# Windowed attention: every second copy of the transposed probabilities moves from ScalarE to VectorE

**Profile.** One profiled execution on the slowest core, in us unless ns is written; L12 is line 12 of the kernel. 1 busy time (PEld: TensorE's weight loads), 2 busy tenths in 40 slices (PEclk: granted clock), 3 DMA queues, 4 the chain that ended last, 5 costly groups with the idle time before them and its releaser, 6 DMA issues. The chain is left out here.

```text
span 2142.7 us, 31589 instructions
## 1 busy us (share of the span) xinstructions
PE 1958.9 (91%) x10106; PEld 1638.1 (76%) x10106; DVE 1355.6 (63%) x2052; ACT 1080.1 (50%) x1533; POOL 193.2 (9%) x176
## 2 busy tenths in 40 slices
PE   7999999999998898799988899998069999999997
PEld 7877777888886777688878778886058888888885
DVE  4346543120002898799976554343989999999994
ACT  4355544221112776566656711110158888888884
POOL 3300002000000000000005000000021111111110
PEclk9999999999998999999999899998579999999998
DMA  4146578343521542011126433331379999999993
GB/s 158 37 109 179 140 191 245 115 132 116 226 73 45 166 119 73 27 40 36 33 81 222 153 117 120 118 129 65 159 267 391 396 389 401 391 402 395 401 392 92
DMA packets 210005, 393.18 MB, mean 184 GB/s; under 512 B 32616, under 2 KB 111720, under 8 KB 209264
## 3 DMA queue, kind: packets, MB, share of 16 engines
q1 hardware_dynamic: 205184, 374.98, 49.7%
q0 software_dynamic: 4752, 17.30, 3.2%
HBM read 317.21 MB, written 75.01 MB: 183 GB/s over the span
## 5 line engine op out<-in xcount | busy, mean ns | idle before, releaser
L2458 DVE TENSOR_TENSOR e_lo<-raw,e_hi 128x1024 fp32r<-128x1024 f32 x384 | 463.3, 1266 | 35.2 <-ACT e_hi L2412 33.4
L2412 ACT ACTIVATE e_hi<-raw 128x1024 fp32r<-128x1024 f32 x384 | 389.3, 1066 | 46.7 <-PE Gps L2350 17.8
L786 DVE TENSOR_TENSOR WL<-w_raw,WH 128x1024 fp32r<-128x1024 f32 (+1 forms) x52 | 61.8, 1192 | 250.1 <-ACT WH L576 250.1
L1026 PE MATMUL PB<-WL,hT_hi 128*128 128x512 f32 x448 | 174.3, 389 | 0.0
L1027 PE MATMUL PB<-WH,hT_lo 128*128 128x512 f32 x448 | 174.3, 389 | 0.0
L1025 PE MATMUL PB<-WH,hT_hi 128*128 128x512 f32 x448 | 174.3, 389 | 0.0
L671 ACT ACTIVATE p_out<-PB 128x512 f32<-128x512 f32 x64 | 38.3, 598 | 248.3 <-PE PB L1027 229.2
L957 PE MATMUL PB<-hT_hi,WH 128*128 128x512 f32 (+1 forms) x368 | 121.8, 391 | 7.3 <-ACT nstat L665 5.3
L1402 PE MATMUL PS<-kb,q 96*128 96x512 f32 x384 | 105.5, 411 | 9.7 <-ACT e L1534 8.5
L959 PE MATMUL PB<-hT_lo,WH 128*128 128x512 f32 (+1 forms) x368 | 112.7, 366 | 0.0
L961 PE MATMUL PB<-hT_hi,WL 128*128 128x512 f32 (+1 forms) x368 | 112.2, 365 | 0.0
(11 more groups left out here) (328 smaller groups left out, 4414.4 us busy)
## 6 DMA issues: line engine op xcount, KB each, us to landing
raw<-in_w_exp_gate SPq DMA_DIRECT2D x128, 512.0 KB, 5.4
raw<-in_w_exp_up SPq DMA_DIRECT2D x128, 512.0 KB, 6.6
raw<-in_w_exp_down SPq DMA_DIRECT2D x128, 512.0 KB, 5.9
w_raw<-in_w_in SPq DMA_DIRECT2D x47, 512.0 KB, 5.0
s_sig<-p_out SPq DMA_DIRECT2D x48, 256.0 KB, 2.0
msig<-s_sig SPq DMA_DIRECT2D x48, 256.0 KB, 2.8
q<-s_qa SPq DMA_DIRECT2D x32, 256.0 KB, 4.7
q<-s_qc SPq DMA_DIRECT2D x32, 256.0 KB, 3.8
```

What stands on the lines that cost most here:

```text
L1026: nc.tensor.matmul(bank, top, WL[:, w, cols], start=False, stop=False)
L2412: nc.scalar.activation(e_hi[s % SPLIT][:], raw[(KT + SLOTS * j + s) % RAW][:], ACT.Copy).then_inc(S["w_hi"], 1)
L2458: nc.vector.tensor_tensor(e_lo[s % SPLIT][:], raw[at][:], e_hi[s % SPLIT][:].bitcast(F32), ALU.subtract)\
```

**Old kernel.**

| what | us |
|---|---|
| median of three runs | 2141.3 |
| profiled execution, its own time | 2144.44 |
| its span in the trace | 2142.7 |
| TensorE busy in 1155 to 1170 (15 us), granted clock | 12.22, 0.79 |
| TensorE busy in 1170 to 1185 (15 us), granted clock | 15.00, 0.98 |
| ScalarE busy in 1170 to 1185 | 12.12 |
| VectorE busy in 1170 to 1185 | 9.00 |
| GpSimd busy in 1155 to 1170, in 1170 to 1185 | 10.09, 0.00 |
| copies of the transposed probabilities, first to last start | 1116.3 to 1206.6 |

**Task.**

```python
def window_gqa(qc, kc, vc, qk_g, sink):
    ...
    kb = band_blocks(k)     # previous, own and next block of 128 keys
    vb = band_blocks(v)
    ...
    sc = jnp.einsum('bnqgrd,bnkgd->bgrnqk', qb, kb) * (C_DIM ** -0.5)
    sc = jnp.where(mask, sc + bias, -1e30)
    m = jnp.maximum(jnp.max(sc, axis=-1, keepdims=True), sk)
    e = jnp.exp(sc - m)
    p = e / (jnp.sum(e, axis=-1, keepdims=True) + jnp.exp(sk - m))
    oc = jnp.einsum('bgrnqk,bnkgd->bnqgrd', p, vb)
```

**Change tried.** In stage C the copy of the transposed probabilities (PT in PSUM to pT in SBUF, 128 x 384 floats) of every odd head is issued on VectorE, ahead of the subtraction of its turn. ScalarE keeps the even heads. The semaphore `pt` becomes `pt0` and `pt1`, and TensorE waits on the one of its head's parity.

```diff
@@ tensor
                 def t_c(t, h):
                     pe.wait_ge(C["exp"], done(n + 1))
-                    pe.wait_ge(C["pt"], done(n - 1))
+                    pe.wait_ge(C[f"pt{h % 2}"], done(4 * t + h // 2))
...
                 def pv_c(t, h):
-                    pe.wait_ge(C["pt"], done(n + 1))
+                    pe.wait_ge(C[f"pt{h % 2}"], done(4 * t + h // 2 + 1))
@@ scalar
                 def pt_c(t, h):
+                    if h % 2:
+                        return
                     n = U_C * t + h
                     act.wait_ge(C["tr"], done(n + 1))
                     act.wait_ge(C["pv"], done(n - 1))
-                    nc.scalar.activation(pT[h % 2][:, 0:3 * WIN], PT[:, 512 * (h % 2):512 * (h % 2) + 3 * WIN], ACT.Copy).then_inc(C["pt"], 1)
+                    nc.scalar.activation(pT[0][:, 0:3 * WIN], PT[:, 0:3 * WIN], ACT.Copy).then_inc(C["pt0"], 1)
@@ vector
+                def pt_odd(t, h):
+                    if h % 2 == 0:
+                        return
+                    n = U_C * t + h
+                    dve.wait_ge(C["tr"], done(n + 1))
+                    dve.wait_ge(C["pv"], done(n - 1))
+                    nc.vector.tensor_copy(pT[1][:, 0:3 * WIN], PT[:, 512:512 + 3 * WIN]).then_inc(C["pt1"], 1)
...
-                sweep(dve, [(0, sub_c), (8, o_c)], U_C, T, peel_last=True)
+                sweep(dve, [(6, pt_odd), (0, sub_c), (8, o_c)], U_C, T, peel_last=True)
```

More of the change, by code:

```diff
@@ L1166, in attention @@
         B = sems("ab_", "q_in0 q_in1 q_in2 q_in3 v_hi v_lo s bias exp tr pt lo pv sum back o sent0 sent1")
-        C = sems("ac_", "q_in0 q_in1 q_in2 q_in3 s sub bias exp den tr pt pv o sent0 sent1 esk")
+        C = sems("ac_", "q_in0 q_in1 q_in2 q_in3 s sub bias exp den tr pt0 pt1 pv o sent0 sent1 esk")
         U_A, U_B, U_C = A_HEADS, B_HEADS, C_HEADS
@@ L1481, in _ @@
             def _(act):
-                for X, names in ((A, ("dist", "exp0", "exp1", "pt", "sq")), (B, ("exp", "pt")), (C, ("exp", "pt", "esk"))):
+                for X, names in ((A, ("dist", "exp0", "exp1", "pt", "sq")), (B, ("exp", "pt")), (C, ("exp", "pt0", "esk"))):
                     for n in names:
@@ L1575, in _ @@
                 ch = Chain(dve, L["dve"])
-                for X, names in ((A, ("sub0", "bias", "comb", "o", "var", "out")), (B, ("bias", "lo", "sum", "o")), (C, ("sub", "bias", "den", "o"))):
+                for X, names in ((A, ("sub0", "bias", "comb", "o", "var", "out")), (B, ("bias", "lo", "sum", "o")), (C, ("sub", "bias", "den", "o", "pt1"))):
                     for n in names:
```

**Predicted.** TensorE was taken to bound stage C, with VectorE's new order using up the slack: 4.2 us for three stalls plus 4 for eight groups less 0.5 gives 2141.3 + 7.7 = 2149 us, range 2141 to 2159.

**Effect.** Run time stayed within half a per cent, up by 0.37%.

The changed kernel takes 2151.55 us (median of seven runs, 2149.07 to 2154.6) where the kernel before takes 2142.34 us in the same comparison (seven runs, 2139.53 to 2145.02). The ratio is 1.0037, 95% interval 1.0026 to 1.0049: slower by 9.2 us between the medians. The profiled execution of the changed kernel has a span of 2149.8 us.

What follows compares the result with a forecast made beforehand.

Steps and rivals of the forecast that it cites:

- TensorE bounds the stage, and ScalarE's relief brings nothing: Stage C: TensorE needs 1.29 us a head; taking about 0.24 us a head of copies off ScalarE shortens nothing in steady state.
- All of the stage's delay reaches the end: Next stage's loads wait for stage C's end, so its 7.7 us delay all reaches the kernel's end.
- The path through VectorE, 3.4 us against 3.37 us of room: Stage C, each group's last head: transposes' end through VectorE and ScalarE to next transposes' start, 3.4 us; three heads leave 3.37.
- The order of VectorE's queue as the cause: Stage C: an odd head's copy stands ahead of the subtraction six heads later, which starts about 1.4 us later.
- The three stalls growing by 1.4 us each: Stage C beside GpSimd's splitting: three places where exponentials wait for the output grow by 1.4 us each, 4.2 us together.
- eight further groups stalling by 0.5 us: Stage C: some eight further groups lose 0.5 us each, 4 us together.
- ScalarE's shorter queue giving back 0.5 us at restarts: Stage C: with fewer copies queued, ScalarE gives back about 0.5 us in all at restarts after stalls.
- The other side of the forecast: Stage C: ScalarE catches up after stalls, TensorE's 5.9 us idle goes, time about 2136 us; chance of faster 0.07.

**Why the prediction was nearly right in size and partly wrong in its steps.**

**The main cause.** In stage C VectorE makes the scales and the output that the first exponential of every group of four heads waits for, and TensorE waits for that exponential three heads later. While GpSimd splits weights it stretches VectorE's small operations, and this path already runs out of slack. The change puts more on that path: a wait for the transposes and a copy, ahead of the subtraction. With GpSimd's splitting moved behind the stage, the changed kernel takes 2158.56 us and the unchanged one 2156.87: 1.7 us apart (four runs each, with overlapping ranges), where with the splitting beside the stage they are 9.2 us apart. In stage C of the traces the change costs 10.7 us (108.9 less 98.2) with GpSimd beside it and 3.5 us (90.3 less 86.8) without, so about 7 us of it come only from the overlap. These are single traces, and two of kernels that take the same time differ by 2.7 us in this stage, so the 7 us are good to about 3.

**TensorE bounds the stage, and ScalarE's relief brings nothing: right.** Without GpSimd's work beside it (1185 to 1200 us, the quiet window) ScalarE's busy time fell from 12.71 to 9.95 us, and TensorE made 126 matmuls in it instead of 129. The copies left on ScalarE wait for the transposes: 19.6 us in the changed kernel between 1125 and 1200.

**All of the stage's delay reaches the end: right.** In the traces the last output of the stage starts 8.5 us later (1217.0 instead of 1208.5) and the merge 8.7 us later; the kernel takes 9.2 us more.

**The path through VectorE, 3.4 us against 3.37 us of room: right in one group of two.** In the quiet window of the changed kernel it is 3.41 us from the end of the transposes that the copy reads (1186.90) to the start of the next ones that hang on it (1190.31), which is no more than TensorE's own pace of 1.30 us a head leaves. In the next group it is 3.58 us (1192.22 to 1195.80), and that head takes TensorE 1.48 us. The copy was estimated at 0.5 us and takes 0.556 us. A wait alone in the copy's place, and an extra copy alone without a new wait, leave the quiet pace at 130 and 129 matmuls per window; only both together, in the change, bring it to 126. That fits the estimate of 1.4 us of slack before the change: 0.95 us of waiting or 0.56 us of copying goes into it, and the sum of 1.5 us does not.

**The order of VectorE's queue as the cause: only part of it.** The prediction had the subtraction start about 1.4 us later, mostly because it stands behind the transposes. With the wait alone the kernel took 2149.53 us, 7.0 us more. But with an extra copy alone, and no new wait, it took 2151.73 us, 8.9 us more. The two do not add up: the change has both and costs 9.2 us. That anything ahead of the subtraction is enough there, because the path then waits for the moment at which a GpSimd operation ends and not for a sum of durations, fits the timelines; no run varies the added time by small steps to show it.

**The three stalls growing by 1.4 us each, and eight further groups stalling by 0.5 us: wrong in count and place.** Beside GpSimd TensorE's waits for exponentials went from three (2.09, 1.06, 2.78: 5.9 us) to five (3.26, 1.18, 2.24, 0.74, 2.15: 9.6 us). That is 3.6 us more; few and long, they lie where a small operation met one of GpSimd's. Eight further groups had no room there, as GpSimd works from 1129.7 to 1166.8 in the trace of the kernel before, some seven groups in all.

**No term for the quiet pace as such and none for the clock: missed.** Where GpSimd is idle, the lost slack shows as 0.20 us in every group of four heads, and the first output comes about 1 us later in the stage: with the splitting moved away, 3.5 us of stage in all. That leaves 7.2 of the 10.7 us for the overlap, and the longer waits are 3.6 of these. The other 3.6 us go with TensorE's granted clock. At half clock a head takes 2.45 us instead of 1.30; the changed kernel has six such heads and the kernel before three, which makes about 3.5 us. Four windows of the changed kernel from 1125 to 1185 have a granted clock of 0.90, 0.84, 0.80 and 0.77, where those of the kernel before have 1.00, 0.89, 0.79 and 0.98; with the splitting moved away the windows from 1125 to 1170 have 1.00 with and without the change. After the waits of 3.26, 2.24 and 2.15 us the transposes took 0.90 us instead of 0.50. No run has the waits without the lower clock, so the share of each is worked out from the traces and not shown by a run.

**The size was met partly by luck.** The forecast was 7.7 us more, as 4.2 for the three stalls, 4 for the eight groups and 0.5 back. The trace has about 3.6 us of waits, 3.5 that need no GpSimd, and 3.6 at half clock, together the 10.7 us of stage, and the kernel took 9.2 us more. The terms that were missing took the place of those that were too high.

**ScalarE's shorter queue giving back 0.5 us at restarts: not seen.** Nothing in the traces shows it. The other side of the forecast, that ScalarE catches up and TensorE's 5.9 us of waits vanish, failed since these waits are ScalarE waiting for VectorE (8.8 us before, 16.4 after), which fewer copies do not shorten.

**My explanation behind the prediction also fell once.** Expecting the order in VectorE's turn to be the cause, I put the copy last in the turn and expected 2141 to 2145 us. It took 2157.0 us. ScalarE's wait for the output went back to 7.2 us, but TensorE then waited 11.3 us for the copies, and it did so in the quiet window too (116 matmuls instead of 129).

**What to carry to other kernels.**

Before work moves to the engine with the most idle time, look for what else waits on that engine's queue: here VectorE was busy 9.7 of 15 us, and the one path that mattered could take 0.95 us of waiting or 0.56 us of copying but not both. An estimate of that path against the pace of the bounding engine gave 3.4 us, where 3.41 and 3.58 were measured in turn. Read the slack where the engine is disturbed, not in the quiet stretch; an extra copy that costs nothing there (129 matmuls per window with and without it) cost 8.9 us in all. And where an engine waits 0.2 us for the bounding engine before its operations, as ScalarE did before its copies, relieving it shortens nothing.

**What the runs showed of the hardware.**

A small VectorE operation with both inputs in SBUF that began while a GpSimd operation ran ended with it, within 0.1 us, in the traces of the kernel before and of the changed one. An addition on four elements a partition, 0.16 us alone, took 2.37 us in the changed kernel:

```profile
1149.99 2.37 POOL L1855 TENSOR_TENSOR mw_lo<-row_in,mw_hi 128x1024 fp32r<-128x1024 f32 x1
1150.01 2.37 DVE L1739 TENSOR_TENSOR small<-small,sk_s 128x4 f32<-128x4 f32 x1
```

Operations that read PSUM are not held up: all 32 of VectorE's copies out of PSUM took 545 to 558 ns, and its subtractions of scores in PSUM and a window in SBUF took 545 to 559 ns. The Trainium skill, page "SBUF — State Buffer", section "SBUF: two separate sides", says that VectorE operations with two SBUF inputs and GpSimd operations that read SBUF take a shared pair of ports as an exclusive lock for the whole instruction, and that the later one blocks. The rows above agree, with 2.37 us for 0.16. Three small operations of the changed kernel that began 0.03 us ahead of GpSimd's took only their 0.16 us.

What I had not expected is how much this costs the kernel before: with the splitting moved out of it, stage C went from 98.2 to 86.8 us (one trace each), 11.4 us for the overlap with some 30 us of GpSimd work. It is cheaper than doing that work alone, since the whole kernel was then slower, 2156.87 us against 2142.52.
